# Hybrid decoder block, one core: weight loads and splits moved, a column regroup written as single columns, a GpSimd wait taken out

### What is the reference?

```python
mod = silu(c) @ W_ada + b_ada            # six rows of 1024: shift, scale, gate, twice
h = rmsnorm(x, norm1_g) * (1.0 + sc1) + sh1
proj = h @ w_in                          # pool channels | z | x,B,C | dt | gates
dt = softplus(dt_raw + dt_bias)
xbc = silu(causal_dwconv(xbc, conv_w, conv_b))
y = ssd_chunked(xs * dt, dt * A, B, C) + d_skip * xs     # 4 groups of 8 heads
y = rmsnorm(y * silu(z), ssd_norm_g)     # the mean of squares runs over all 2048 channels
u = sigmoid(g_A) * (y_pool @ W_A) + sigmoid(g_B) * (y @ W_B)
x = x + g1 * (u @ w_out)                 # then rmsnorm, a top-2 of 32 experts, final rmsnorm
```

### What was edited?

In the start phase the loads of the first two projection tiles are issued four W_ada tiles later, and ScalarE makes their high parts after the logarithm of the dt chain and no longer ahead of it; GpSimd's low parts follow the high parts. The regroup of shift and scale takes sixteen matmuls of one column each and no longer four of four columns. In the second phase the low part of the next branch tile (the first one in groups 0 to 2) is made after all four yl and no longer after the first, and GpSimd starts on the squares without waiting for the last yl.

```diff
--- before.py
+++ after.py
@@ -226,7 +226,7 @@
                     sp.dma_start(w[:], a["w_in"][0, :, COL_DT:COL_DT + HEADS].rearrange("(k p) n -> p k n", p=P)).then_inc(wdt_in, 16)
                     sp.dma_start(bias[:], a["dt_bias"][0].partition_broadcast(P)).then_inc(wdt_in, 16)
                     sp.dma_start(a_log[:], a["a_log"][0].partition_broadcast(P)).then_inc(wdt_in, 16)
-                if n == 2 * KT:
+                if n == ADA_TILES - 4:
                     for i in range(2):
                         sp.dma_start(w_first["first_raw"][:, i], a["w_in"][0, :, COL_X + i * P:COL_X + (i + 1) * P]
                                      .rearrange("(k p) n -> p k n", p=P)).then_inc(first_in[i], 16)
@@ -298,9 +298,6 @@
                 for b in range(2):
                     act.activation(h_tmp[:, k % 2, b * HALF:(b + 1) * HALF], ps_t[k % 2][b][:], ACT.Identity,
                                    bias=sh1[:, k:k + 1], scale=gs1[:, k:k + 1]).then_inc(h_made, 1)
-            for i in range(2):
-                act.wait_ge(first_in[i], 16)
-                act.activation(w_first["first_hi"][:, i], w_first["first_raw"][:, i], ACT.Copy).then_inc(first_hi_made, 1)
             for b in range(2):
                 act.wait_ge(raw_done, b + 1)
                 act.activation(raw_rows[:, b * HALF:(b + 1) * HALF], ps_raw[b][0:HEADS, :], ACT.Copy).then_inc(raw_read, 1)
@@ -310,6 +307,9 @@
             act.activation(ex[:], mag[:], ACT.Exp, scale=-1.0).then_inc(ex_made, 1)
             act.wait_ge(u_made, 1)
             act.activation(ln_u[:], u[:], ACT.Ln).then_inc(ln_made, 1)
+            for i in range(2):
+                act.wait_ge(first_in[i], 16)
+                act.activation(w_first["first_hi"][:, i], w_first["first_raw"][:, i], ACT.Copy).then_inc(first_hi_made, 1)
             act.wait_ge(dif_made, 1)
             act.activation(decay, dif[:], ACT.Exp).then_inc(dec_made, 1)
             act.activation(exp_end, exp_end, ACT.Exp).then_inc(dec_made, 1)
@@ -416,9 +416,9 @@
                 ada_step(n)
             pe.wait_ge(consts_made, 4)
             pe.wait_ge(first_made, 1)
-            by_part = ps_cols[:, 256:256 + 2 * KT].rearrange("p (q m) -> p m q", q=QUADS)
-            for m in range(HALF // P):
-                mm = pe.matmul(by_part[:, m, :], mod_first[:, m * P:(m + 1) * P], kept.ident[:, 0::32],
+            for j in range(2 * KT):
+                q, at = j // 4, j % 4 * P
+                mm = pe.matmul(ps_cols[:, 256 + j:257 + j], mod_first[:, at:at + P], kept.ident[:, q * 32:q * 32 + 1],
                                start=True, stop=True)
             mm.then_inc(sh_summed, 1)
             pe.wait_ge(x_normed, TT)
@@ -632,7 +632,6 @@
                     pool.tensor_tensor(xcT[:, 0:NX, ch], xcT[:, 0:NX, ch], bc(gcol[:, 1, :].unsqueeze(2), [P, NX, P]),
                                        ALU.mult).then_inc(skip_made, 1)
                 add_skip(TT - 1)
-                pool.wait_ge(yl_made, g * NX + NX)
                 for j in range(NX):
                     pool.wait_ge(sq_made, g * NX + j + 1)
                     pool.wait_ge(sq_added, g * NX + j + SQ_CREDIT)
@@ -848,11 +847,11 @@
                     y_lo(j)
                     if j == 0:
                         z_gate(NX - 1)
-                        if not last:
-                            lo(branch_tile(0, last))
                     if j + 2 < NX:
                         y_gate(j + 2)
-                lo(branch_tile(1, last))
+                lo(NPROJ + 1)
+                if not last:
+                    lo(branch_tile(1, last))
                 dve.wait_ge(acc_zeroed, 3)
                 for n in range(NBR):
                     for b in range(2):
```

### What did one profiled run look like?

One profiled execution on the slowest core, in us unless ns is written; L12 is line 12 of the kernel. 1 busy time (PEld: TensorE's weight loads), 2 busy tenths in 40 slices (PEclk: granted clock), 3 DMA queues, 4 the chain that ended last, 5 costly groups with the idle time before them and its releaser, 6 DMA issues. The chain is left out here.

```text
span 1969.2 us, 25327 instructions
## 1 busy us (share of the span) xinstructions
PE 1849.8 (94%) x8917; PEld 1223.1 (62%) x8917; DVE 899.0 (46%) x1155; ACT 518.9 (26%) x946; POOL 486.9 (25%) x475
## 2 busy tenths in 40 slices
PE   4899999999999999899999998995999999999993
PEld 1478878787878887778788886885333333333331
DVE  2566746664665566376422223634323322332333
ACT  3324512441343245123311112211111111111113
POOL 0113510540072025200000000102344444444441
PEclk7999999999999999999999999995899999999997
DMA  8732221322141222221322221536999999799995
GB/s 359 281 89 87 80 69 53 113 67 65 43 123 57 65 75 91 98 69 38 83 57 73 54 74 67 189 111 264 416 401 364 394 400 400 255 397 399 399 376 180
DMA packets 176957, 358.30 MB, mean 182 GB/s; under 512 B 16916, under 2 KB 100580, under 8 KB 173796
## 3 DMA queue, kind: packets, MB, share of 16 engines
q1 hardware_dynamic: 153572, 304.15, 41.3%
q0 software_dynamic: 14064, 28.77, 5.3%
q10 hardware_dynamic: 9232, 24.14, 3.9%
HBM read 335.21 MB, written 29.90 MB: 185 GB/s over the span
## 5 line engine op out<-in xcount | busy, mean ns | idle before, releaser
L1902 PE MATMUL p_up<-p_ring,p_xT 128*64 128x512 f32 x1504 | 335.8, 599 | 0.7 <-ACT p_xT L1803 0.7
L104 PE MATMUL p_pair<-p_hT_hi,p_first_hi 128*128 128x512 f32 x576 | 240.1, 417 | 4.0 <-DVE p_acc L861 2.4
L1902 PEld LDWEIGHTS p_up<-p_ring,p_xT 128*64 128x64 f32 x1504 | 104.7, 138 | 198.5 <-issue 197.4
L105 PE MATMUL p_pair<-p_hT_lo,p_first_hi 128*128 128x512 f32 x576 | 224.9, 390 | 0.0
L106 PE MATMUL p_pair<-p_hT_hi,p_first_lo 128*128 128x512 f32 x576 | 224.8, 390 | 0.0
L1913 PE MATMUL p_y<-p_w,p_sT 128*64 128x512 f32 x768 | 175.4, 599 | 1.0 <-ACT p_sT L1811 1.0
L1846 DVE SCALAR_TENSOR_TENSOR p_th<-p_th,p_up 128x256 f32<-128x256 f32 x47 | 19.8, 421 | 336.3 <-ACT p_th L1807 336.3
L104 PE MATMUL p_pair<-p_hT_hi,p_w_hi 128*128 128x512 f32 x384 | 150.5, 392 | 3.4 <-DVE p_w_lo L1150 3.4
L106 PE MATMUL p_pair<-p_hT_hi,p_w_lo 128*128 128x512 f32 x384 | 150.1, 391 | 0.0
L105 PE MATMUL p_pair<-p_hT_lo,p_w_hi 128*128 128x512 f32 x384 | 150.1, 391 | 0.0
L1855 DVE COPY p_w<-p_ring 128x1024 f32<-128x1024 f32 x188 | 130.7, 695 | 37.3 <-PE p_y L1913 37.2
(11 more groups left out here) (345 smaller groups left out, 3097.4 us busy)
## 6 DMA issues: line engine op xcount, KB each, us to landing
p_ring<-in_w SPq DMA_DIRECT2D x384, 512.0 KB, 15.5
p_ada<-in_ada_w SPq DMA_DIRECT2D x24, 1024.0 KB, 7.6
p_first_raw<-in_w_in SPq DMA_DIRECT2D x40, 512.0 KB, 4.0
p_seg<-acs_rows ACTq DMA_DIRECT2D x32, 512.0 KB, 4.2
p_raw<-in_w_in SPq DMA_DIRECT2D x24, 512.0 KB, 3.9
p_x<-in_x SPq DMA_DIRECT2D x16, 512.0 KB, 10.7
p_first_raw<-in_w_branch_ssd SPq DMA_DIRECT2D x16, 512.0 KB, 3.3
p_exp_l<-exp_rows ACTq DMA_DIRECT2D x56, 128.0 KB, 2.9
```

The source lines that it names most:

```text
L104: pe.matmul(out, hi, rhs_hi, start=start, stop=False)
L105: pe.matmul(out, hi, rhs_lo, start=False, stop=False)
L1902: mm = pe.matmul(ps_up[h * BLOCK:(h + 1) * BLOCK].rearrange("t (m n) -> t m n", m=2), xT[:, k % 4, k // 4], w[:, :, h], start=(k == 0), st ...
```

### How long did it take before?

| | |
|---|---|
| median of 3 runs | 1972.41 us (1970.85 to 1974.72) |
| the profiled execution | 1970.85 us, its span 1969.2 us |
| TensorE matmul busy | 1849.8 us, 94% of the span |
| VectorE, ScalarE, GpSimd busy | 899.0, 518.9, 486.9 us |
| granted TensorE clock, mean | 0.965 of full speed |
| granted TensorE clock, 20 to 40 us | 0.51 |
| granted TensorE clock, 80 to 90 us | 0.66 |
| the fused multiply-add of the convolution (L774, VectorE, 128x1024, 72 times) | 1283 ns shortest, 1285 median, 2407 longest |
| the skip addition (L609, GpSimd, 128x512, 32 times) | 1277 ns shortest, 1294 median, 2216 longest |

### Did it help?

The edit cost 2.2% of the run time.

The changed kernel takes 2017.21 us (median of 4 runs, 2014.93 to 2018.36) where the kernel before takes 1973.26 us (median of 4, 1970.85 to 1974.72). The ratio is 1.0223, 95% interval 1.0205 to 1.0241: slower by 44 us. The span of the profiled execution is 2017.1 us, 47.9 us longer than before; its mean granted TensorE clock is 0.955 where 0.965 was.

What follows compares the result with a forecast made beforehand. TensorE was taken to bound the second phase, any wait at the branch lengthening the run. Terms of 28 + 5 + 7 + 3 + 3 = 46 us, lowered a little for overlap, gave 2014 us, 8 in 10 between 1988 and 2029.

Steps and rivals of the forecast that it cites:

- Hold-ups between VectorE and GpSimd: Second phase, groups 0 to 2: four squares of 2.7 us each paid in VectorE's chain, +8 to +10 us a group, about +28.
- The other outcome that it weighed: Whole kernel: VectorE wins every meeting with GpSimd, earlier yl save last-group waits, dt chain loses contention early; 1968 us.
- Low clock after the wait: Second phase: TensorE's clock is low after a long idle time, about +2 us per group, +7 in all.
- The last group: Last group of the second phase: TensorE follows each yl directly, so hold-ups cost about +5 us.
- The split without interference: Ahead of the branch, groups 0 to 2: tile ready at about 241.7, a TensorE wait of 0.5 us each.
- The dt chain: Start phase: GpSimd's two low parts, 5.52 us, move in and hold VectorE by two thirds of that, +3 us.
- The later loads: Start phase: issuing the loads later gains nothing, as no wait there ends on them.
- The regroup: Start phase: from 8 weight loads in 0.97 us to 32, on the path, +2.5 to +3 us.
- The sum: Whole kernel: 28 + 5 + 7 + 3 + 3 = 46 us, taken a little lower for overlap, giving 2014 us.

### Why was the prediction right, and where its sizes were off?

**The main cause.** GpSimd's additions of the squares and VectorE's gates and low parts were laid over each other, and a VectorE operation that runs into such an addition is held for most of its length (3.46 us where 1.28 was, beside an addition of 2.41); the split of the weight tile that TensorE needs was put behind all of it. TensorE is idle for 7.87 us ahead of the branch in each of three groups, where it did not wait before. With GpSimd's wait put back alone, the late split kept, the idle time is 0.87 us and the kernel takes 1985.0 us in place of 2017.2. With the split put back alone, the squares still free to start early, there is no idle time in these groups and the kernel takes 1986.8 us. Each half alone costs little in these groups; together they cost about 31 us there (23.6 idle, 7.3 of low clock), of 47 that the two traces are apart at the end of the last group. With additions of half the length the idle time falls to 3.55 us, so it is their length that is paid.

**Hold-ups between VectorE and GpSimd: the mechanism right, the size 4 us too high.** The prediction said that each of the four additions, 2.7 us long, would be paid in VectorE's chain, 8 to 10 us a group and 28 in three. (Its own figures, a tile ready at 241.7 and four times 2.7 us more, give 252.5 and not the 251 that it names.) Measured: four operations of about 3.4 us in place of 1.2 to 1.3, about 2.1 us of hold for each, and 7.87 us idle, 23.6 in three groups. The other outcome that it weighed, VectorE winning every meeting with GpSimd, did not come about. The prediction read the hold-ups from a split that took 2.64 us beside the squares and 1.22 without them, and from the longest and shortest of a fused multiply-add. That is the step to learn: an operation with a shortest case of 1283 ns, a median of 1285 and a longest of 2407 was being held by something in its long case. The Trainium skill, "SBUF — State Buffer", section "SBUF: two separate sides", describes a port pair that VectorE (with two inputs from SBUF, against a GpSimd operation that reads SBUF, or in a mode that uses two ports) and GpSimd take as "an exclusive lock, not a bandwidth split", for a whole instruction. The trace agrees: a VectorE operation with one of its inputs in PSUM, beside GpSimd's low parts in the kernel before, took 0.42 us as always, and in the changed kernel two of the same size with both inputs in SBUF took 2.11 and 2.44 us. One with a single input from SBUF was held as well in the kernel before (1.10 us where 0.29).

**Low clock after the wait: right.** Forecast +2 us a group from the 0.66 seen after a shorter wait; measured 2.2, 2.8 and 2.3 us. The granted clock is 0.50 (1.2 GHz) during and after the wait, and 1.00 (2.4 GHz) again about 5 us after TensorE has work. The Trainium skill, "TensorE: Matmul & The Clock Gate", Part 1, tells of the same two levels, low after idleness.

**The last group: right in kind, a little low.** Forecast +5; TensorE waits 2.1 us more for the first yl and loses 4.0 more behind that, 6.1 us in all. Of the 4.0 us 2.1 are waits for the other yl (2.9 where 0.8 was); the matmuls themselves last 1.7 us longer, at a granted clock of 0.50 for the first two microseconds.

**The split without interference: right within 0.4 us.** Forecast a wait of 0.5 us a group; 0.87 with GpSimd's wait put back.

**The dt chain: right in its trace, the measured cost higher.** Forecast that two thirds of GpSimd's 5.52 us would land on VectorE's chain, +3. Two steps of 0.42 us took 2.11 and 2.44, 3.7 us in all; the step that GpSimd had held up before lost its 0.8 (0.29 us where 1.10 was); the chain is 2.9 us longer, and about 1 us comes back. The later loads gained nothing, as forecast. With only the later loads and high parts put into the kernel before, it takes 4.5 us more; the chain gives 2 of these, and why the start phase was slower ahead of it stays open.

**The regroup: mis-sized by half.** Forecast +2.5 to +3, from the 0.12 us a pass of the kernel before; 32 passes took 6.95 us in the changed kernel, +5.9, and the regroup put alone into the kernel before costs 7.1 us. The pass count was right, the price was not: at half clock a pass takes 0.217 us, and the eight passes of before had run in a stretch at full clock. The low clock also lasted longer behind the regroup, for another 1.3 us, which the forecast left out. The Trainium skill, "TensorE: Matmul & The Clock Gate", section "LDWEIGHTS (loading the stationary operand)", puts a load's time in nanoseconds at its columns divided by 1.2, which is an estimate of 107 for 128 columns. At full clock the trace is near it, 0.12 us for a load and its short matmul together; at half clock the measured 0.217 us decides.

**The sum.** The terms as told add to 46 us, which on 1972.4 is 2018; the forecast took 4 off for overlap, to 2014, and the traces show no such overlap. The traces add up to 47 us at the pool phase (9.9 in the start phase, 31 in groups 0 to 2, 6.1 in the last), where the forecast had 6, 35 with its clock term, and 5. That the total came so near is in part luck: the idle time was put 4 us too high, the start phase 4 us too low. The two profiled executions are 48 us apart (2018.97 and 1970.85 us), the medians 44.

### What carries over to other kernels?

Before an operation of GpSimd is let go earlier, look at what VectorE does in the same microseconds, and how far that is from the engine that sets the pace: a wait that looks idle may be what keeps the two apart. Slack and interference multiply: VectorE's delay of 8 us was free in three groups as long as TensorE's next tile had been split ahead of it, with half a microsecond to spare at the last low part of y, and cost all of it when the split stood behind it. And take the price of a short TensorE stretch at the clock that it may find, not only at the one seen in a profile.

### What did the runs show of the hardware that was not expected?

- A held VectorE operation is recorded as a long one (3.46 us for 1.28), not as idle time before it: a view of waits alone does not show it, the spread of one group's lengths does. With GpSimd's operation cut from 2.4 to 1.3 us the held one fell from 3.46 to 2.34.
- Thirty-two short passes with 128x128 weight loads, back to back, ran in the changed kernel at a granted clock of 0.50 from 42 to 48 us, after 0.95 from 40 to 42; the clock did not rise while they ran. In the kernel with the regroup alone the same passes met the full clock for a part of the time and took 5.06 us in place of 6.95. In the profiles of five kernels the same 32 passes took 4.75, 5.06, 5.07, 6.95 and 6.96 us, so this one stretch can differ by 2 us with the clock that it meets.
